# Feed-forward by half products on one core: VectorE's order in the first two pairs, and the store of the sums kept apart

**Trace summary.** The page is one execution under the profiler, slowest core; times in us unless marked ns, Lnnn a source line. Parts: engine busy times, 40 slices in busy tenths (PEclk is TensorE's granted clock), DMA queues, the critical chain, the costliest instruction groups (busy, mean ns, idle before and its releaser), DMA issues.

```text
span 2001.5 us, 34002 instructions
## 1 busy us (share of the span) xinstructions
PE 1907.0 (95%) x13428; PEld 1831.9 (92%) x13428; DVE 1464.8 (73%) x1650; ACT 835.1 (42%) x1266; POOL 689.8 (34%) x428
## 2 busy tenths in 40 slices
PE   7999999999999999999999999899999998999997
PEld 7998989989888898989999999798999998999996
DVE  5788765888378692887846752798877878678877
ACT  5347313463235622365134431564544443433332
POOL 3322212221222221222223334145545444545475
PEclk9999999999999999999999999999999999999999
DMA  5221214112141211412274434134444454444234
GB/s 175 68 95 33 67 56 131 43 43 65 57 132 43 74 44 48 131 35 73 87 231 129 130 96 155 64 109 160 136 156 140 141 186 148 162 156 140 87 98 173
DMA packets 215869, 215.03 MB, mean 107 GB/s; under 512 B 18850, under 2 KB 168994, under 8 KB 215714
## 3 DMA queue, kind: packets, MB, share of 16 engines
q1 hardware_dynamic: 215714, 212.86, 32.8%
HBM read 148.81 MB, written 64.01 MB: 106 GB/s over the span
## 4 chain that ended last, share of the span: by engine, by line
PE 71%; DVE 15%; ACT 4%; issue 4%; DMA 3%; POOL 1%; SPq 1%; DVEq 0%; POOLq 0%; ACTq 0%
PE psum L598 36%; PE psum L1294 23%; PE psum L1013 2%; DVE arena L1963 2%; PE psum L436 1%; DVE arena L2047 1%; PE psum L992 1%; PE psum L1003 1%; PE psum L1046 1%; PE psum L1070 1%; ACT gate_logits L1393 1%; DVE arena L2031 1%; DVE arena L2083 1%; DVE arena L2082 1%; DVE arena L2032 1%
## 5 line engine op out<-in xcount | busy, mean ns | idle before, releaser
L598 PE MATMUL psum<-h_hi,w_hi 128*128 128x352 f32 x1644 | 367.5, 332 | 23.3 <-DVE h_lo L1880 12.2
L598 PE MATMUL psum<-h_hi,w_lo 128*128 128x352 f32 x1548 | 335.0, 324 | 0.0
L598 PE MATMUL psum<-h_lo,w_hi 128*128 128x352 f32 x1548 | 334.6, 324 | 0.0
L410 POOL CAST w_hi<-w_raw 128x1024 fp32r<-128x1024 f32 x60 | 73.6, 1227 | 742.6 <-PE psum L598 736.7
L598 PEld LDWEIGHTS psum<-h_hi,w_hi 128*128 128x128 f32 x1644 | 275.7, 190 | 42.5 <-issue 24.1
L598 PEld LDWEIGHTS psum<-h_hi,w_lo 128*128 128x128 f32 x1548 | 266.5, 189 | 0.0
L598 PEld LDWEIGHTS psum<-h_lo,w_hi 128*128 128x128 f32 x1548 | 264.4, 189 | 0.0
L1963 DVE SCALAR_TENSOR_TENSOR arena<-arena,conv_w_now 128x1024 f32<-128x1024 f32 x120 | 164.9, 1374 | 2.6
L412 POOL TENSOR_TENSOR w_lo<-w_raw,w_hi 128x1024 fp32r<-128x1024 f32 x60 | 164.3, 2739 | 4.8
L1476 ACT ACTIVATE arena<-psum 128x128 f32<-128x128 f32 (+7 forms) x64 | 41.5, 649 | 137.9 <-PE psum L1003 137.9
L1996 DVE TENSOR_TENSOR_SCAN arena<-arena 128x128 f32<-128x128 f32 (+7 forms) x64 | 92.6, 1448 | 2.2
(11 more groups left out here) (431 smaller groups left out, 4911.4 us busy)
## 6 DMA issues: line engine op xcount, KB each, us to landing
w_raw<-in_w_in SPq DMA_DIRECT2D x60, 512.0 KB, 3.9
w_raw<-in_w_ff SPq DMA_DIRECT2D x80, 256.0 KB, 3.9
hid_d<-h_lo_plain SPq DMA_DIRECT2D x14, 1056.0 KB, 4.2
g_d<-gate_logits SPq DMA_DIRECT2D x24, 528.0 KB, 2.7
gates<-g_d SPq DMA_DIRECT2D x24, 528.0 KB, 3.6
x_again<-hid_d SPq DMA_DIRECT2D x46, 264.0 KB, 3.5
h_lo_plain<-hid_d SPq DMA_DIRECT2D x36, 264.0 KB, 2.9
h_hi_plain<-in_w_ff SPq DMA_DIRECT2D x36, 256.0 KB, 6.0
```

Source lines behind the costliest of these rows:

```text
L410: pool.tensor_copy(wh[:, s, :, :], raw[:, s, :, :]).then_inc(w_hi_set, 1)
L598: mm = pe.matmul(ps[:, b0 + g, 0:GW], w[:, k, :], x[:, k, g * GW:(g + 1) * GW], start=(k == 0 and w is w_hi and x is xh), stop=(k == kt - ...
```

**Timings so far.**

| what | before |
| --- | --- |
| median of 3 runs | 2000.66 us (1998.54 to 2003.85) |
| the profiled execution | 2003.33 us, its span 2001.5 us |
| TensorE matmul busy in the span | 1907.0 us (95%) |
| VectorE busy | 1464.8 us (73%) |
| ScalarE busy | 835.1 us (42%) |
| GpSimd busy | 689.8 us (34%) |
| granted TensorE clock, mean | 0.99 of full speed |

**Reference program.**

```python
h = _rmsnorm(x, W['g_pre_ffn'][l])
ff = jnp.square(jax.nn.relu(h @ W['w_ff1'][l])) @ W['w_ff2'][l]
x = x + _rmsnorm(ff, W['g_post_ffn'][l])
```

**Change tried.** In `hid_sums(0)` the low part of the fourth sum of h is made after two of the four block sums and not behind all of them. The store of pair 0's sums is issued only after its three block stores have landed, and the writers of pair 2's blocks wait for these three alone. In pair 2 the additions of VectorE that free banks come ahead of the weight sums of pair 3 and of `hid_first(1)` (the scaling, sums and hence the store of pair 1), which goes to the end of the pair. In pair 3 the weight sums of pair 4 and the sums of pair 2 go behind the first two additions. Later pairs keep their order. The number of operations does not change.

```diff
         def blocks_set(n):
-            return 2 * (n + 1) if n < 2 else 4 * n
+            return 2 if n == 0 else 6 if n == 1 else 4 * n
+
+        def wait_blocks_stored(eng, n):
+            eng.wait_ge(pair_stored[n % 2], 48 if n == 0 else 64 * (n // 2 + 1))
...
                 sp.dma_start(hid_d[:, 7 * n + 6, :], hid_block(n, 3)).then_inc(pair_stored[n % 2], 16)
+                if n == 0:
+                    wait_blocks_stored(sp, 0)
                 sp.wait_ge(t_set, 10 + 4 * (n + 1))
                 sp.dma_start(hid_d[:, 7 * n + 2:7 * n + 6, :], tb).then_inc(pair_stored[n % 2], 16)
...
                 act.wait_ge(unit_done, UB + q + 3)
-                wait_pair_stored(act, n - 2)
+                wait_blocks_stored(act, n - 2)
...
-            def hid_sums(n):
+            def hid_sums(n, between=None):
...
                 dve.tensor_tensor(t3, b22, b12, ALU.subtract).then_inc(t_set, 1)
+                if between:
+                    between()
                 dve.wait_ge(t_set, o + 1)
...
-            hid_sums(0)
-            x_sum_lo(3, fl[:, :, HT:T], xq(1, 1), fh[:, :, HT:T])
+            hid_sums(0, lambda: x_sum_lo(3, fl[:, :, HT:T], xq(1, 1), fh[:, :, HT:T]))
 
             for n in range(2, NP1):
...
+                ws = lambda: weight_sums(("up", n + 1) if n + 1 < NP1 else ("down", (0, 0)))
                 if n > 2:
                     hid_scale(n - 1, hid_block(n - 1, 3), slice(HT, T), 4 * n - 5)
-                    weight_sums(("up", n + 1) if n + 1 < NP1 else ("down", (0, 0)))
+                    if n > 3:
+                        ws()
                     hid_scale(n - 1, hid_block(n - 1, 1), slice(HT, T), 4 * n - 4)
-                    if n - 1 < NP1 - 2:
+                    if 3 < n < NP1 - 1:
                         hid_sums(n - 1)
                 dve.wait_ge(unit_done, UB + q + 2)
                 dve.wait_ge(p_act, 2 * (n - 2) + 1)
-                wait_pair_stored(dve, n - 2)
+                wait_blocks_stored(dve, n - 2)
                 dve.tensor_tensor(v2(c11), v2(u), halves(q + 1), ALU.add).then_inc(p_dve, 1)
                 dve.wait_ge(unit_done, UB + q + 4)
                 dve.tensor_tensor(v2(u), v2(u), halves(q + 3), ALU.add).then_inc(p_dve, 1)
                 if n == NP1 - 1:
                     weight_sums(("down", (0, 1)))
-                if n == 2:
-                    hid_first(1)
-                hid_scale(n, c11, slice(0, HT), 4 * n - 3)
-                if n == 2:
-                    weight_sums(("up", 3))
+                if n == 3:
+                    ws()
+                    hid_sums(2)
+                if n > 2:
+                    hid_scale(n, c11, slice(0, HT), 4 * n - 3)
                 dve.wait_ge(p_dve, o + 2)
                 dve.wait_ge(unit_done, UB + q + 5)
                 dve.tensor_tensor(v2(c22), v2(u), halves(q + 4), ALU.add).then_inc(p_dve, 1)
+                if n == 2:
+                    ws()
+                    hid_scale(n, c11, slice(0, HT), 4 * n - 3)
...
                 dve.tensor_tensor(v2(c12), v2(c12), halves(q + 6), ALU.add).then_inc(p_dve, 1)
+                if n == 2:
+                    hid_first(1)
```

**Estimate beforehand.** TensorE was taken to set the time, with no slack behind it. Of 8.6 us in gaps and low clock, 2.3 us was taken off, leaving 6.3 us gained: 1994.4 us, range 1991.0 to 1999.0 us.

**Effect.** Run time stayed within half a per cent, up by 0.39%.

The changed kernel took 2009.22 us in the median of nine runs (2007.61 to 2010.96), the kernel before 1999.88 us in nine runs beside them (1996.81 to 2004.15). The ratio is 1.0039 with a 95% interval of 1.0030 to 1.0048: slower by 0.39%, some 8 us (the two medians differ by 9.3 us). The profiled execution took 2009.70 us, its span 2007.9 us.

A forecast was written before the change was run, and what follows sets the result against it.

The forecast's parts named there:

- the two small gaps: TensorE's gaps of 1.38 and 1.27 us in the first two pairs: the first should go almost wholly, the second too.
- the first bank of pair 3: Pair 3's first addition still waits for pair 1's store, about 4.35 us after the last sum; some 2 us gap.
- one term for the store: The 2.3 us taken off the 8.6 us, for a new gap of some 2 us at pair 3's bank.
- the new gap: TensorE's wait of some 2 us for pair 3's bank, claimed too short to bring the clock down.
- the strongest way to be wrong: Late sums of pair 1 and late weights of pair 4 open a gap over 4 us, low clock behind; about 2002 us.
- The bound: The most the change can give back on TensorE, about 8.6 us: three gaps of 6.25 us plus 2.33 us.
- the slow product: TensorE's product behind the 3.60 us gap, at clock 0.55: 5.41 us against 3.08 us ahead of it, 2.33 us more.

**Why the prediction was wrong.**

The forecast was 1994.4 us, 0.3% faster; the kernel became 0.39% slower (ratio 1.0039, 1.0030 to 1.0048).

**The main cause.** The change puts the scaling and sums of pair 1 at the end of pair 2 on VectorE. Their store goes out at 1366.1 us of the span instead of 1356.6, and in SyncE's queue the loads of the weights of pair 4 stand behind that store, as those of pair 5 stand behind the store of pair 2's sums. These weights land so late that VectorE's weight sums wait for them (to 1375.0 us for pair 4, to 1395.6 us for pair 5). With nothing changed on VectorE and the loads alone moved ahead of the stores the ratio fell from 1.0039 to 0.9999. With the sums of pair 1 alone put back to their old place it fell to 0.9997. With the order of pair 3 alone put back it stayed at 1.0039, and with both put back it was 0.9990. With the load of pair 5 alone moved ahead it was 1.0015, so both loads have a share. The late sums thus cost time by way of the loads behind them, whichever order pair 3 has.

**Right: the two small gaps.** I said that the gaps of 1.38 and 1.27 us would go, since the low part and the bank-freeing addition come earlier. In the changed kernel's trace neither is there.

**Right in kind, but not the end of it: the first bank of pair 3.** I reckoned that the sums of pair 1 come some 8 us later, that their store needs about 4.35 us, and that this leaves a gap of some 2 us at that bank. It was 2.93 us: the last sum ended at 1366.06 us, 9.5 us later than before, and the addition that waits for the store began at 1372.07, 6.0 us behind it.

**The step that failed.** I saw that "the weights of pair 4 are loaded behind that store as well", and gave that load no price. The sum had one term for the store, and none for what waits for the weights. What waits for them in the trace is ScalarE, whose casts of the weights stand ahead of a copy that frees a bank (a gap of 2.01 us); VectorE's weight sums and the sums behind them, which come late to the next addition (1.24 us); and then the same once more for pair 5 (5.56 us in pair 4, with a granted clock of 0.56 behind it and a product of 5.17 us instead of 3.00). The gaps sum to 11.74 us, where I had left some 2 and the kernel before had 6.25. The forecast also took the new gap to be too short to bring the clock down; but behind the gaps of 2.93 and 2.01 us the clock fell to 0.51, and two products took 7.60 us instead of 5.84. These 5.5 us of longer gaps and 1.8 us of low clock are most of the 7.6 us by which the last half product of the layer began later in the trace. As the strongest way to be wrong I had named this mechanism, with one late load and one gap of over 4 us that only eats the gain; there were two late loads, and they cost more than the gain.

**What the loads cost in detail.** Each of pair 4's and pair 5's loads took 5.7 us in the median from issue to landing in the changed kernel (4.0 to 6.5) against 3.7 (2.9 to 4.9) before. Before, 3.2 and 4.4 us lay between the issue of the store and that of the loads; in the changed kernel 0.46 and 0.47 us, so that 1056 KB of store and 1024 KB of load ran together. The Trainium skill, "DMA: Bandwidth & Descriptors", section "Queues, rings and completion order", says that on each DMA engine descriptors of one issuer are consumed in the order of its ring; the trace is in keeping with that, as the first load of pair 4, issued 0.46 us behind the store, landed no earlier than it (both at 1372.0 us), but it does not show the order within one engine. SyncE's issue of the four loads took 4.17 us behind the store, against 2.03 before.

**The bound was wrong too.** I took TensorE's gaps and the slow product, 8.6 us, as what could be won. But TensorE stood still there because VectorE's queue was late, and taking a gap away only lets TensorE come earlier to the next wait. With the first part of the change alone (the low part made early, pair 0's sums stored apart) the first gap went and the second grew from 1.27 to 2.40 us, with the low clock behind it now (0.50 from 1362 to 1364 us). With pair 1's sums and the order of pair 3 put back, so that of VectorE's new order only pair 0's low part and pair 2's earlier addition were left, the gaps were 1.29 and 4.51 us, in sum 5.80 against 6.25, and the ratio was 0.9990 (0.9979 to 1.0001). Over the eight traces (the two kernels and six variants) the last half product of the layer began 230 to 233 us behind the first addition of pair 4, whatever gaps lay ahead of it, and that addition stood 60.6 us behind the first half product before, 59.7 at the earliest in the variants and 69.2 in the changed kernel. In the kernel before its end, 1395.3 us, was some 3.6 us ahead of the product that needs its bank (an estimate: 1381.43 plus six products of 2.92 us is 1399.0). By this estimate about 3.6 us and not 8.6 was to be won, unless VectorE's own queue became shorter or waited less; the change removes none of its operations. No run here reached even 3.6 us, so the bound itself is not shown.

**The order of pair 3 changes nothing in the sum.** The weight sums and block sums that it defers fall due one pair later. It also holds back the load of pair 5's weights, which stands behind the store of pair 2's sums: with pair 1's sums alone put back VectorE still waited 4.59 us for those weights. With pair 1's sums in their old place the largest gap stood at pair 4's first bank in one order (5.40 us) and at pair 3's in the other (4.51 us), with 2000.77 and 2000.66 us. With those sums late the ratio was 1.0039 in either order. VectorE was busy 15.9 of 20 us in the steady stretch from 1420 to 1440 us of the kernel before, so it has some 4 us a pair to catch up with.

**What stays open.** Three variants show a stage shorter by 0.7 to 2.1 us in their trace than the kernel before, and no shorter time beyond the interval. A gain of that size is not told from none here. No run took both the early loads and the old place of pair 1's sums.

**What to carry to other kernels.**

When an operation is moved later in an engine's queue, follow its store too: every load that stands behind that store in the issuing queue moves with it, and so does all that waits for those loads. A gap of TensorE that another engine releases is not yet a gain: first ask whether that engine also reaches the next bank earlier, since otherwise the wait only moves there. Work that is deferred on an engine with 4 us of slack in 20 is due again one round later.

**What the runs showed of the hardware.**

VectorE's subtractions with both inputs in SBUF took 0.70 us alone and up to 1.80 us while GpSimd was at work. In the changed kernel's VectorE timeline the four sums of pair 2 took 5.9 us (1379.62 to 1385.56), where those of pair 1, with GpSimd at rest, took 2.7 us (1363.37 to 1366.06):

```profile
1379.62 1.78 DVE L2291 TENSOR_TENSOR h_lo_plain<-hid_end 128x528 f32<-128x528 f32 x1
1381.33 1.78 DVE L2292 TENSOR_TENSOR h_lo_plain<-mix_rstd,hid_end 128x528 f32<-128x528 f32 x1
1383.03 1.79 DVE L2296 TENSOR_TENSOR h_lo_plain<-mix_rstd,h_lo_plain 128x528 f32<-128x528 f32 x1
1384.85 0.71 DVE L2298 TENSOR_TENSOR h_lo_plain<-h_lo_plain,mix_rstd 128x528 f32<-128x528 f32 x1
```

GpSimd's timeline over the same time has two rows, and it ends where VectorE becomes fast again:

```profile
1379.11 1.73 POOL L908 TENSOR_TENSOR w_lo<-w_raw,w_hi 128x512 fp32r<-128x512 f32 x1
1380.80 3.45 POOL L908 TENSOR_TENSOR w_lo<-lane_sums,w_hi 128x512 fp32r<-128x512 f32 x2
```

The Trainium skill, "SBUF — State Buffer", section "Who interferes with whom", says that a VectorE instruction with two SBUF inputs contends with a GpSimd instruction that reads SBUF, and that the order of issue decides which of the two is blocked; the trace agrees that they contend, with 1.78 against 0.71 us on VectorE. GpSimd's subtractions took longer too, 1.73 us here against 1.30 at 1389.49 us, so which of the two was blocked is not shown. The price of work deferred on VectorE thus depends on what GpSimd does at its new place.

The first half product began between 1329.67 and 1335.09 us of the span in the eight traces, though nothing ahead of it in the program differs between the kernels. That spread of 5.4 us is nearly as large as the gain of 6.3 us that was forecast, and it is why times of different traces are compared from that product on.
